# Tokens laid with the quarter of the sequence innermost; retention scores and absorbed values only for own tokens that can see a quarter

**Trace summary.** The page is one execution under the profiler, slowest core; times in us unless marked ns, Lnnn a source line. Parts: engine busy times, 40 slices in busy tenths (PEclk is TensorE's granted clock), DMA queues, the critical chain, the costliest instruction groups (busy, mean ns, idle before and its releaser), DMA issues.

```text
span 1139.0 us, 17076 instructions; the slowest of 8 cores (1128.6 to 1139.0 us)
## 1 busy us (share of the span) xinstructions
PE 1051.9 (92%) x5790; PEld 715.2 (63%) x5790; DVE 693.2 (61%) x1099; ACT 398.3 (35%) x687; POOL 67.3 (6%) x95
## 2 busy tenths in 40 slices
PE   3699999999999998949997999999999999889886
PEld 1277788788778878538994654455555555445443
DVE  4866655455556462453888354176557456999796
ACT  3411111011111111011117233086556334778685
POOL 2300100000000000000000100000000000100011
PEclk9789999999999998979998899999999999999998
DMA  8989888868877877781999883289979999999980
GB/s 262 319 301 276 247 269 249 278 230 242 253 250 242 252 233 242 223 254 77 304 276 350 277 281 148 77 259 272 269 261 339 332 313 278 345 334 314 341 315 17
DMA packets 40964, 296.09 MB, mean 260 GB/s; under 512 B 5193, under 2 KB 5217, under 8 KB 8477
## 3 DMA queue, kind: packets, MB, share of 16 engines
q1 hardware_dynamic: 36384, 253.78, 68.2%
q0 software_dynamic: 4496, 41.22, 12.2%
HBM read 290.49 MB, written 26.48 MB: 278 GB/s over the span
## 4 chain that ended last, share of the span: by engine, by line
PE 79%; DVE 10%; ACT 3%; issue 2%; DVEq 2%; DMA 2%; ACTq 1%; POOL 0%; SPq 0%; POOLq 0%
PE ps L404 9%; PE ps L360 9%; PE ps L361 8%; PE ps L374 7%; PE ps L376 6%; PE ps L375 6%; PE ps L347 5%; PE ps L667 5%; PE ps L572 5%; PE ps L678 5%; DVE weight_parts L975 4%; PE ps L564 3%; ACT weight_parts L770 2%; DVE sample_products_wide L995 2%; DMA _then_absorbed_then_tail<-x_t 2%
## 5 line engine op out<-in xcount | busy, mean ns | idle before, releaser
L975 DVE TENSOR_TENSOR weight_parts<-weight_blocks,weight_parts 128x512 fp32r<-128x512 f32 x496 | 339.0, 705 | 173.3 <-ACT weight_parts L770 161.1
L770 ACT ACTIVATE weight_parts<-weight_blocks 128x512 fp32r<-128x512 f32 x496 | 305.3, 630 | 382.4 <-PE ps L361 196.7
L374 PE MATMUL ps<-weight_parts,stationary_u_yr_h 128*65 128x512 f32 x320 | 130.8, 409 | 17.6 <-DVE weight_parts L975 15.2
L404 PE MATMUL ps<-weight_blocks,hen_ret_scores_then_proj 128*64 128x512 f32 (+1 forms) x640 | 129.8, 539 | 12.8 <-DVEq L1012 12.8
L361 PE MATMUL ps<-scaled_input_high,weight_parts 128*128 128x258 f32 x512 | 135.1, 285 | 0.0
L360 PE MATMUL ps<-scaled_input_high,weight_parts 128*128 128x256 f32 x512 | 134.4, 283 | 0.0
L375 PE MATMUL ps<-weight_parts,stationary_u_yr_h 128*65 128x512 f32 x320 | 128.2, 401 | 0.0
L376 PE MATMUL ps<-weight_parts,stationary_u_yr_h 128*65 128x512 f32 x320 | 128.1, 400 | 0.0
L995 DVE SCALAR_TENSOR_TENSOR sample_products_wide<-weight_blocks,hen_ret_scores_then_proj,sample_products_wide 128x1024 f32<-128x1024 f32 x90 | 117.0, 1300 | 6.0 <-issue 2.1
L360 PEld LDWEIGHTS ps<-scaled_input_high,weight_parts 128*128 128x128 f32 x512 | 98.0, 191 | 0.0
L361 PEld LDWEIGHTS ps<-scaled_input_high,weight_parts 128*128 128x128 f32 x512 | 97.5, 191 | 0.0
(11 more groups left out here) (246 smaller groups left out, 1195.0 us busy)
## 6 DMA issues: line engine op xcount, KB each, us to landing
weight_blocks<-w_main SPq DMA_DIRECT2D x234, 1024.0 KB, 8.9
_then_absorbed_then_tail<-x_t SPq DMA_DIRECT2D x4, 1026.0 KB, 10.3
weight_blocks<-w_kvc SPq DMA_DIRECT2D x4, 1024.0 KB, 10.1
es_then_rows_then_states<-x_n POOLq DMA_DIRECT2D x4, 1024.0 KB, 10.7
es_then_rows_then_states<-cache POOLq DMA_DIRECT2D x3, 1024.0 KB, 11.6
new<-cache POOLq DMA_DIRECT2D x3, 1016.0 KB, 11.6
es_then_rows_then_states<-state POOLq DMA_DIRECT2D x1, 2048.0 KB, 10.0
rs_out<-es_then_rows_then_states POOLq DMA_DIRECT2D x4, 512.0 KB, 3.8
```

The lines of the kernel that those rows point to most:

```text
L374: pe.matmul(out, stat(1, k), hi, start=(k == 0), stop=False)
L404: mm = pe.matmul(ps[s * OWN:(s + 1) * OWN, bank, 0:width], u_near[:, k, OWN:2 * OWN], w[:, kk, s * width:(s + 1) * width], start=(k == 0), ...
L770: act.activation(parts[:, 0, p % PARTS, :], slot(b)[:, (p % 4) * CG:(p % 4 + 1) * CG], ACT.Copy).then_inc(s_hi, 1)
L975: dve.tensor_tensor(parts[:, 1, p % PARTS, :], slot(SPLIT[p // 4])[:, (p % 4) * CG:(p % 4 + 1) * CG], parts[:, 0, p % PARTS, :].bitcast(F3 ...
```

**Timings so far.**

- median of 3 runs: 1138.57 us (1136.45 to 1139.86)
- profiled execution: 1140.5 us; its span on the slowest core 1139.0 us
- spans of the cores: 1128.6 to 1139.0 us
- PE, VectorE, ScalarE busy: 92%, 61%, 35%
- PE share of the chain of waits: 79%
- L667 (scores) and L678 (absorbed values) in the chain: 5% each

**Task.**

```python
# per head h, tokens t and s, u = rms_norm(x) * g_pre
o[t] = sum over s <= t of gamma_h ** (t - s) * (q[t] . k[s]) * v[s]
k[s] = u[s] @ Wk_h * RK ** -0.5
v[s] = u[s] @ Wv_h
```

**Patch.** The token order of each core is rearranged: in each of its three runs (tokens of other cores, of the partner core, own) the quarter of the sequence becomes the innermost index. So positions b, b+4, b+8, ... hold the tokens of quarter b, and own token column (r, q) is in quarter q. All token blocks of four become strided slices, and the x rows, `decay` and `kdec` are laid out to match by the host. Block b of the scores, of the decay product and of the absorbed values is computed for own tokens of quarters b to 3 alone (`seen`).

```diff
+    def seen(columns, b):
+
+        return columns.rearrange("p (h r q) -> p h r q", h=H, q=TB)[:, :, :, b:TB]
...
             for b in range(TB):
-                pe.matmul(ps[:, 7, b:b + 1], rstd0[0:1, b * P:(b + 1) * P], ones[0:1, 0:1], start=True, stop=True)
+                pe.matmul(ps[:, 7, b:b + 1], rstd0[0:1, b:T:TB], ones[0:1, 0:1], start=True, stop=True)
...
                 for r in range(TB):
-                    out, c = ps[:, 2 + r, :], slice(r * P, (r + 1) * P)
+                    out, c = ps[:, 2 + r, :], slice(r, T, TB)
                     pe.matmul(out, u_lo[:, k, c], hi, start=(k == 0), stop=False)
                     pe.matmul(out, u_hi[:, k, c], hi, start=False, stop=False)
                     mm = pe.matmul(out, u_hi[:, k, c], lo, start=False, stop=(k == KD - 1))
...
             for k in range(KD):
-                mm = pe.matmul(ps[:, 2 + b, :].rearrange("p (h c) -> p h c", h=H), U[:, k, b * P:(b + 1) * P], qp[:, k, :, 0:OWN],
+                mm = pe.matmul(seen(ps[:, 2 + b, :], b), U[:, k, b:T:TB], qp[:, k, :, 0:OWN].rearrange("p h (r q) -> p h r q", q=TB)[:, :, :, b:TB],
                                start=(k == 0), stop=(k == KD - 1))
...
             for b in range(TB):
-                mm = pe.matmul(ps[:, 2 + d % 4, :], x_rows[:, b, d * P:(d + 1) * P], pr[:, b, :], start=(b == 0), stop=(b == TB - 1))
+                mm = pe.matmul(seen(ps[:, 2 + d % 4, :], b), x_rows[:, b, d * P:(d + 1) * P], seen(pr[:, b, :], b), start=(b == 0), stop=(b == TB - 1))
...
-            dve.scalar_tensor_tensor(out=pr[:, b, :], in0=ps[:, 2 + b, :], scalar=rms2[:, b:b + 1], in1=decay[:, b, :], op0=ALU.mult, op1=ALU.mult)
+            dve.scalar_tensor_tensor(out=seen(pr[:, b, :], b), in0=seen(ps[:, 2 + b, :], b), scalar=rms2[:, b:b + 1],
+                                     in1=seen(decay[:, b, :], b), op0=ALU.mult, op1=ALU.mult)
...
 def token_order(c):
     t = np.arange(T)
-    return np.concatenate([t[t % 4 != c % 4], t[t % 8 == (c + 4) % 8], t[t % 8 == c]])
+    runs = t[t % 4 != c % 4], t[t % 8 == (c + 4) % 8], t[t % 8 == c]
+    return np.concatenate([r.reshape(TB, -1).T.reshape(-1) for r in runs])
```

More of the change, by code:

```diff
@@ L1550, in core_constants @@
     decay = np.where(d >= 0, np.exp(np.maximum(d, 0) * lg[None, :, None]), 0.0) * RK ** -0.5
-    decay = decay.reshape(TB, P, H * OWN).transpose(1, 0, 2).reshape(P, -1)
-    kdec = (np.exp((T - 1 - t) * lg[c]) * RK ** -0.5).reshape(TB, P).T
+    decay = decay.reshape(P, -1)
+    kdec = (np.exp((T - 1 - t) * lg[c]) * RK ** -0.5).reshape(P, TB)
     far = NK - np.arange(NK + 1)
@@ L1614, in core_inputs @@
     kvc = kvc.reshape(4, 4, P, 2 * RK).transpose(0, 2, 1, 3).reshape(4, P, 2048)
-    out = {"w_main": main, "w_kvc": kvc, "x_t": x_t, "x_n": x[t].reshape(TB, P, D).transpose(1, 0, 2), "x_o": cols[A2:],
+    out = {"w_main": main, "w_kvc": kvc, "x_t": x_t, "x_n": x[t].reshape(P, TB, D), "x_o": cols[A2:],
            "g_row": a["g_pre"], "gp_row": a["g_post"], "gr_row": a["g_ret"], "vecs": a["g_pre"][0].reshape(KD, P).T, "p_t": p_t,
```

**Estimate beforehand.** TensorE's matmuls were taken to set the time: 41.2 us saved by fewer columns and a shorter decay product, minus 5 (3 for transfer contention, 2 for strides), about 36 us, gives 1102.5 us, range 1094 to 1121.

**Outcome.** New time over old: 0.9736, so faster.

| | before | changed |
|---|---|---|
| median | 1139.21 us (4 runs, lowest 1136.45) | 1109.86 us (4 runs, 1109.58 to 1114.01) |
| profiled execution, span of its slowest core | 1140.5 us, 1139.0 us | 1114.01 us, 1112.5 us |
| mean span of the 8 cores in it | 1135.6 us | 1106.9 us |

The ratio is 0.9736 (95% interval 0.9675 to 0.9797): faster, by 29 to 30 us.

A forecast was written before the change was run, and what follows sets the result against it.

The forecast's parts named there:

- the time goes with the columns down to 128: Scores and absorbed values: pass time falls with columns; each set of four bursts from 54.9 to about 34.5 us.
- the sum: Whole kernel: 41.2 us saved in scores, absorbed values and last decay product, minus 5, about 36 us, giving 1102.5 us.
- The 0.4 us forecast for the last decay product on VectorE: Decay products on VectorE shrink, but only the last lies on the path, saving about 0.4 us.
- strides cost 2 us: Strided operands and short runs may slow the 128-column passes, losing 2 to 10 us; 2 us booked.
- the weight load's 0.19 to 0.21 us: TensorE: a weight load of 128 columns is recorded at this length and overlaps.
- the ring and the slack: Absorbed and gate stage: seven-block ring and slack around the scores absorb most transfer contention; 3 us taken back.
- a DMA share of 1.0: Absorbed and gate stage: DMA share already about 1.0, while four groups shrink from 36 to 31 us for the same bytes.
- The strongest way to the other side: Head keys and values: strided loads of 0.43 us add 38 us, the 256 passes save nothing, ending near 1177 us.

**Why the prediction was right, and where its size was off.**

The main cause is the one that was forecast: TensorE sets the time here, and the scores and absorbed values stream fewer columns through it. With the new order and all columns the two stages took 84.6 and 146.1 us, as long as the 84.2 and 146.1 us of the kernel before. With fewer columns in the old order they took 63.5 and 131.2 us; the change itself took 68.35 and 131.7 us. The measured median fell from 1139.2 to 1109.9 us, ratio 0.9736 (0.9675 to 0.9797). Forecast were 1102.5 us and a range of 1094 to 1121 us.

Point by point:

- That the time goes with the columns down to 128, 20.4 us less in each of the two stages: right for operands that lie side by side. With the columns cut by whole heads, 256 and 128 columns took 10.49 us for 64 passes, and a group of absorbed values 8.63 us, as the sum had it. In the whole of the scores stage that was 20.7 us. The 0.4 us forecast for the last decay product on VectorE were 0.3: TensorE's wait for it went from 1.0 to 0.7 us.
- That strides cost 2 us: this is the term of the sum that was too small. In the scores they cost 4.9 us (68.35 against 63.5 us), and in the absorbed values 1.0 us in each of four groups (9.63 against 8.63). The head's keys and values, which load strided weights ahead of the scores, took 1.0 to 1.8 us longer. Two causes were separated by experiment. A weight load of every fourth float sets a floor of about 0.232 us a pass (14.84 us for 64 passes with that stride alone), where 128 columns with a contiguous load took 0.112 us. A moving operand read in runs of one float goes at half the rate: 128 columns last as long as 256 (records of 395 and 387 ns), against 274 ns when they are read side by side, and the 1.0 us of a group, over its 8 passes of 128 columns, makes 0.236 us of the 0.112 us. The prediction took the weight load's 0.19 to 0.21 us for the new order too; it is 0.31 us there. For the last quarter of the scores both causes give the same 0.23 us, and no run tells which sets it there.
- That the ring and the slack take most of the contention, and 3 us come back: the mechanism was right. It was argued from a DMA share of 1.0, which holds for a part of the stage; its mean was 0.85, and 0.95 in the changed kernel. With six copies of cache rows left out (1 MB each, memory to memory, started beside the absorbed values) the absorbed stage of the changed kernel fell from 131.7 to 129.6 us, so contention took 2.1 us there. But the two costs partly hide each other, which the prediction did not see. With all strided reads gone the groups were 4 us shorter in total and the stage still took 131.2 and 131.6 us, since TensorE then waited 4.6 to 6.5 us for weights instead of 2.7 to 3.6. An execution with the strided reads of the changed kernel and its sums side by side took 133.6 us, so up to 2 us of such a difference can lie between executions, and at most half of the 4 us came through. Only without the copies did the layout without strides reach 125.7 us, so contention takes 5.5 us there (131.2 against 125.7): 4.1 us of waits, and the rest in slower passes, on most cores at a lower granted clock behind the longest wait (0.50 for 2 us behind one of 4.8 us).
- The sum: 41 us less 4.9 us (strides in the scores), less 6.0 us (strides and transfers in the absorbed values), less the 1.7 us by which the scores began later is 28.4 us, and the mean of the cores fell by 28.7 us. Predicted were 36 us, with 5 booked against the 41 where 12.6 were due. That the 1.7 us are those of the head's keys and values is not shown: the start of the scores differs by more than that from core to core.
- The strongest way to the other side was a strided load of 0.43 us, which would have made each of the 192 matmuls of the head's keys and values that long: the direction was real, the size was not. The record went from about 0.2 to 0.31 us. These matmuls already took 0.23 to 0.24 us each, as long as the floor of 0.232 us, so that all 192 lost 1 to 2 us.

The Trainium skill, page "SBUF — State Buffer", section "Door 1: The DMA port swizzle", speaks of 16-byte lines and says that two hits a line are needed to absorb the latency. For the absorbed values, whose moving rows begin at such a line, the runs agree: two floats of a line (256 columns in runs of two) went at nearly full rate, a record of 387 ns against 379, and one float of a line at half, 395 against 274 ns. The same place says that "any non-contiguous PSUM access pattern significantly slows down matmuls". Here the measurement decides against it for float32 sums of 128 to 384 columns: sums written in runs of one, two and three floats took the same 274, 379 and 486 ns as when written side by side.

**What to carry to other kernels.**

Cutting columns of a matmul pays in proportion only while the shorter pass stays above its other floors, so price the weight load and the moving read with the address pattern that the change introduces, and choose an order that leaves at least two neighbouring floats of each 16 bytes in the moving operand where the passes are short. Whether two neighbouring floats help the weight load too was not tried. Look also at what the next limit of the stage is: with the DMA share at 0.95 at least half of a further saving of 4 us on TensorE went into waits, and it came through whole only when transfers that have no hurry (the cache copies) were taken out of that stage. Judge such a change by the length of the stage, as well as by that of its instructions.

**What the runs showed of the hardware.**

- A float32 weight load of 128 columns with a stride of 16 bytes has a record of 0.31 us instead of 0.19 to 0.21, and successive passes then come no closer than 0.232 us. Under 512 columns of a float32 pass (0.429 us) it is free.
- Writing sums with a stride of 16 bytes cost nothing in passes of 128 columns (274 ns, and 10.49 us for 64 passes, either way).
- Six copies of 1 MB from memory to memory in a stage of 131 us held up the weight blocks (17 to 19 us from issue to landing instead of 9) enough to idle TensorE 4.1 us longer when its own work was 20 us shorter (5.5 against 1.4 us), and not at all when the stage took 146 us (1.4 us).
- Behind a wait of 4.8 us in that stage TensorE's granted clock was 0.50, the lower of its two levels, for 2 us; on the cores whose longest wait was 2.2 us or less it stayed at 1.00 over the stage.
